# Building a weight table in 32 slots in place of 48, ahead of a dense expert pass

## The edit

The build's 64 groups are spread over 32 slots, two in every slot (513 to 544), and everything that is counted from `DENSE_AT` comes 16 slots sooner: it is 548 and no longer 564, and the dense steps stand in slots 548 to 746. The routed slots stay 0 to 767, and the number of groups, steps, buffers and bytes stays.

```diff
 BUILD_AT = MIX_AT[LAST] + FAST_STEPS["blocks"] + TILES * PERIODS[LAST] + FAST_TAIL["rows"] + 4
-BUILD_SLOTS = 48
+BUILD_SLOTS = 32
 DENSE_AT = BUILD_AT + BUILD_SLOTS + 7
 DENSE_LAG = 2
 DENSE_SLOTS = 200
```

## What the kernel has to compute

```python
fv, fi = lax.top_k(cand, K)
eidx = jnp.take_along_axis(cidx, fi, axis=-1)      # 128 tokens x 8 heads x 16 experts
g = jax.nn.softmax(fv, axis=-1)
ue = expert_u[eidx]
ve = expert_v[eidx]
act = gelu(jnp.einsum('td,thkd->thk', xt, ue))
return jnp.einsum('thk,thkd->td', (g * act), ve)
```

## Where the time went without the edit

| | before |
|---|---|
| median of three runs | 3098.28 us (3096.65 to 3100.13) |
| the profiled execution, its own time | 3102.96 us |
| its span | 3101.4 us |
| PE busy | 2620.7 us, 85% |
| DVE busy | 2137.8 us, 69% |
| ACT busy | 802.4 us, 26% |
| POOL busy | 1621.3 us, 52% |
| DMA moved | 1071.75 MB, mean 346 GB/s |

### Profiler output for the unedited kernel

The page is one execution under the profiler, slowest core; times in us unless marked ns, Lnnn a source line. Parts: engine busy times, 40 slices in busy tenths (PEclk is TensorE's granted clock), DMA queues, the critical chain, the costliest instruction groups (busy, mean ns, idle before and its releaser), DMA issues.

```text
span 3101.4 us, 36389 instructions
## 1 busy us (share of the span) xinstructions
PE 2620.7 (85%) x12372; PEld 1662.7 (54%) x12372; DVE 2137.8 (69%) x5237; ACT 802.4 (26%) x1766; POOL 1621.3 (52%) x1567
## 2 busy tenths in 40 slices
PE   8999998866877767778687787667999999999998
PEld 6898744323444344444354443445666666666664
DVE  5451646457989879887988887774677755565556
ACT  2231213212323223232243243783111101000001
POOL 0000356577666666655656567665445554455544
PEclk9999999977887878988798798778999999999999
DMA  7103689799999999998989999999999999999998
GB/s 260 49 29 140 229 317 345 282 409 364 382 408 370 397 379 381 385 360 322 403 336 386 353 376 388 393 361 403 371 372 378 383 402 402 403 401 401 402 399 303
DMA packets 338896, 1071.75 MB, mean 346 GB/s; under 512 B 33876, under 2 KB 74136, under 8 KB 337688
## 3 DMA queue, kind: packets, MB, share of 16 engines
q0 software_dynamic: 221184, 805.40, 67.3%
q1 hardware_dynamic: 117528, 264.01, 22.8%
HBM read 1029.03 MB, written 40.26 MB: 345 GB/s over the span
## 4 chain that ended last, share of the span: by engine, by line
PE 55%; DVE 17%; DMA 12%; issue 5%; POOL 5%; ACT 4%; SPq 1%; DVEq 0%; ACTq 0%; POOLq 0%
PE bank L2209 20%; PE xs L2209 15%; PE xs_ahead L2209 14%; DVE work L2021 6%; PE acc L2209 6%; DMA weights<-u_blocks 4%; DMA work<-expert_u,chosen 4%; POOL work L1276 3%; POOL work L1256 3%; DMA work<-expert_v,idx_v 2%; DVE work L1673 2%; DVE work L1681 2%; ACT work L1296 1%; DVE rest L1905 1%; DMA out<-y 1%
## 5 line engine op out<-in xcount | busy, mean ns | idle before, releaser
L1256 POOL DMA_INDIRECT work<-expert_u,chosen x716 | 771.9, 1078 | 837.1 <-DVE dots L2021 351.8
L1276 POOL DMA_INDIRECT work<-expert_v,idx_v x516 | 518.6, 1005 | 399.8 <-PE acc L2209 260.3
L2021 DVE CUSTOM_DVE_ANT_0 work<-work,xs 128x1024 f32<-128x1024 f32 x418 | 506.4, 1216 | 62.4 <-DMA work<-expert_u,chosen 51.4
L2209 PE MATMUL xs_ahead<-work 64*128 64x128 f32 (+3 forms) x1746 | 426.1, 402 | 91.1 <-ACT weights L1296 41.2
L2209 PE MATMUL bank<-weights 128*128 128x256 f32 x2016 | 465.8, 385 | 22.8 <-DMA weights<-u_blocks 22.8
L2021 DVE CUSTOM_DVE_ANT_0 work<-work 128x1024 f32<-128x1024 f32 x298 | 364.1, 1223 | 162.2 <-DMA work<-expert_u,chosen 159.1
L2209 PEld LDWEIGHTS bank<-weights 128*128 128x128 f32 x2016 | 388.6, 193 | 130.6 <-issue 54.4
L2209 PE MATMUL acc<-work,lw 128*32 128x512 f32 x2064 | 338.7, 716 | 91.7 <-DMA work<-expert_v,idx_v 89.4
L2209 PEld LDWEIGHTS xs_ahead<-work 128*128 128x128 f32 (+1 forms) x1746 | 261.9, 214 | 245.2 <-issue 199.4
L1673 DVE TENSOR_TENSOR work<-work,weights 128x256 f32<-128x256 f32 x128 | 54.5, 426 | 371.3 <-ACT work L1544 294.7
L2209 PE MATMUL bank<-weights,n2T 128*128 128x256 f32 x1024 | 265.5, 418 | 23.6 <-ACT lw L1296 22.1
(11 more groups left out here) (281 smaller groups left out, 3516.2 us busy)
## 6 DMA issues: line engine op xcount, KB each, us to landing
work<-expert_v SPq DMA_DIRECT2D x128, 512.0 KB, 13.7
weights<-u_blocks SPq DMA_DIRECT2D x126, 512.0 KB, 14.6
work<-kv_dram SPq DMA_DIRECT2D x72, 256.0 KB, 6.2
weights<-w_dram SPq DMA_DIRECT2D x32, 512.0 KB, 20.2
w_dram<-weights SPq DMA_DIRECT2D x7, 2048.0 KB, 11.0
weights<-w_in SPq DMA_DIRECT2D x6, 2048.0 KB, 19.3
work<-expert_u,chosen POOLq DMA_INDIRECT x716, 8.6
mix_dram<-work SPq DMA_DIRECT2D x34, 256.0 KB, 3.3
```

Source lines behind the costliest of these rows:

```text
L1256: pool.indirect_dma_start(out=slot(s), out_offset=None, in_=expert_u, in_offset=bass.IndirectOffsetOnAxis(ap=chosen[:, G % PICKED_HEADS, k ...
L1276: pool.indirect_dma_start(out=slot(s), out_offset=None, in_=expert_v, in_offset=bass.IndirectOffsetOnAxis(ap=picks, axis=0)).then_inc(v_la ...
L2021: nc.vector.tensor_tensor_reduce(slot(s), slot(s), rows, 1.0, 0.0, ALU.mult, ALU.add, dots[:, d:d + 1]).then_inc(dotted, 1)
L2209: return nc.tensor.matmul(out_, lhsT, rhs, start=start, stop=stop, skip_group_check=True)
```

## Forecast, written ahead of the run

It took the table build as bound by a chain between engines, the dense pass by TensorE and DMA together. Sum: 3098 + 60 (build) + 40 (bare slots) - 10 (seam) = 3188 us, between 3135 and 3222.

## Timing with the edit

Run time went up by 2.9%.

The changed kernel took 3188.34 us (median of four runs, 3183.6 to 3193.91), the kernel before on the same chip 3097.47 us (3095.18 to 3100.13). The ratio is 1.0287, with a 95% interval of 1.0271 to 1.0303: 2.9% slower.

The account below looks back on a forecast made before the run.

Parts of the forecast that it names:

- the dense pass: The 128 dense steps in 200 slots: their own gathers, TensorE's products and the length were to stay unchanged.
- the seam: Between build and dense pass: with less gather traffic, last table store and first dense loads land some 10 us sooner.
- the build's term: Table build: 32 slots with two groups each take about 238 us, 60 us more than before.
- the bare slots: Behind the dense pass: sixteen slots of gathers, dots and adds with nothing beside them, about 40 us.
- The loop over a pair: Table build: ScalarE scales both new groups, then copies the two old ones, closing a loop of 7.4 to 7.6 us a slot.
- TensorE's two products: Table build: the products of two groups on TensorE, taken as 3.91 us within each slot's loop.
- The build before: The unchanged kernel's 64 groups in 48 slots, read as 1936.85 to 2114.67, 178 us or 2.8 us a group.
- The way to the other side: Rival: gather traffic and ScalarE pace the build, about 130 us; bare slots give back less, 3085 us; faster had chance 0.04.

## Afterwards

### Why the prediction was right, and what in it missed

The prediction was a sum: 60 us more for the build, 40 us for sixteen bare slots behind the dense pass, 10 us back at the seam between build and dense pass, the dense pass unchanged: 3188 us. The measured 3188.34 us agrees in direction and in total, and the loop that lengthens the build is the one that was described. That the total fits to the microsecond is luck: the build's term was 24 us too large (35.8 for 60), and the bare slots (45.7 for 40), the dense pass (9.4 for 0), the seam (8.1 back for 10) and the time ahead of the build (4.1 for 0) were together 21 us too small.

**The main cause.** The change takes sixteen routed slots out of the build, and the build, which should have become shorter, became 35.8 us longer (184.1 to 219.9), because with two groups in every slot ScalarE's order closes a loop over the pair. The slots taken out had to run with nothing beside them behind the dense pass, for 45.7 us. With ScalarE's order turned to copy, scale, copy, scale, and nothing else changed, the build fell to 156.4 us and the kernel from 3188.34 to 3121.62 us (the two ran on different chips, on which the kernel before took 3097.47 and 3104.01 us; in ratios to it, from 1.0287 to 1.0065). So about three quarters of the loss hang on the order of these instructions. The other cost is the bare tail, which the turned order leaves at 77.0 us. Made by itself in the kernel before, by ending the dense steps sixteen slots sooner, it lengthened the tail from 31.9 to 76.9 us and the kernel from 3104.01 to 3131.51 us. What the turned order would give the kernel before was not tried.

**The loop over a pair: right in kind, too large.** The prediction put it at 7.4 to 7.6 us a slot. Many slots took just that (7.38 us in the chain). But the mean was 219.9 / 32 = 6.9 us. The term that was mis-sized is TensorE's two products, taken as 3.91 us. They took 3.77 us at a granted clock of 0.50, which is the lower of its two levels, 1.2 GHz, and less where the clock rose to 2.4 GHz in the meantime. Two pairs in the chain of the changed kernel, and the same two by busy time (window, length, PE, PEld, DVE, ACT, POOL, granted clock, DMA share, GB/s):

```profile
2017.15 2.65 PE xs_ahead L2209 x16
...
2023.41 3.77 PE xs_ahead L2209 x16
```

```profile
2017.20:2019.80 2.60, 2.58 (x16) 2.28 (x16) 1.23 (x1) 0.91 (x2) 0.94 (x1) 0.73 0.71 200
...
2023.40:2027.10 3.70, 3.69 (x16) 3.46 (x16) 1.22 (x1) 1.09 (x3) 0.94 (x1) 0.50 0.84 282
```

The two shortest pairs of this stretch follow other work of TensorE: it summed gathered rows from 2007.5 to 2009.7 us; the pair behind them took 2.02 us, the next 2.65, the one after that 3.77 again. From the timeline:

```profile
2011.22 2.02 PE L2209 MATMUL xs_ahead<-work 128*128 128x128 f32 x16 [1.50 <-ACT weights L1296]
```

One measured pair, 3.91 us, had been taken for all.

**The build before was read too short.** It was taken from the first long scaling in the chain, 1936.85 us, to the last long piece of copying, 2114.67 us, for 178 us in all. The first compare had started at 1935.6, and the last table store was issued only at 2119.7, behind one more scaling, product and copy, so the build was 184.1 us. These 6 us, and 18 us from the loop (238 foreseen, 219.9 measured), make the 60 us into 35.8.

**The bare slots: near in size, on another engine.** They were forecast as 40 us, by VectorE at 2.34 us a slot or the DMA at 2.6, and cost 45.7 us. VectorE's pace came as forecast: sixteen more dots at a measured 2.39 us (20 of them in 3111.5 to 3156.9) are 38 us. But VectorE did not set the end of the tail. The chain of waits runs over GpSimd from 3121 to 3167 us, in which it issued 30 gathers, 1.54 us each, so two a slot take 3.1 us, more than VectorE's 2.4. The last gather started 12.6 us behind the last gelu before and 56.4 us after, 43.8 us later, and its rows of `expert_v` landed only at 3175.3. The term left out was GpSimd's pace at gathers. In the kernel before with only the dense steps ending sixteen slots sooner, the chain of the tail ran over GpSimd too.

**The dense pass was held to be unchanged; it took 9.4 us more.** The step that failed is the claim that what TensorE does in it stays the same. Four sums of gathered rows, of slots that stood in the build before, came into it. TensorE's busy time on `acc` in the dense pass, from its first product that waited for `u_blocks` to the last gelu (window, length, PE, PEld, DVE, ACT, granted clock, DMA share, GB/s), first before, then after:

```profile
2149.40:3069.50 920.10, 5.77 (x48) 1.25 (x48) 1.22 (x1) 0.00 (x0) 0.99 1.02 392
```

```profile
2182.80:3110.80 928.00, 13.47 (x112) 2.92 (x112) 1.22 (x1) 0.00 (x0) 0.99 1.01 388
```

That is 7.7 us more, and these windows differ by 7.9. The other 1.6 us stand at the start of the pass, in the wait for `u_blocks`. With the changed kernel's steps in 216 slots the pass took 27.7 us more still; with 184 slots in the kernel before it took 25.8 us less, 6.1 of them in that first wait. So its length hangs on the gathers beside it as well as on TensorE. The DMA moved 392 GB/s over it before and 394 with 216 slots. The Trainium skill, page "DMA: Bandwidth & Descriptors", section "Specifications", gives 435 GB/s as the fabric's ceiling; the trace agrees in that no dense pass came above it, and 394 is 91% of it.

**The seam: right for the store, not for the loads.** It was forecast that the last table store and the first dense loads land some 10 us sooner. From the issue of the last store to the first gelu 8.1 us came back (17.3 to 9.2), as the last part of the store took 8.29 us in the chain after and 15.92 before. The piece of the chain behind it, the wait for `u_blocks`, took 14.58 us after and 13.41 before. That the store was quicker because the slow build left the DMA idle fits the DMA's share of 0.67 in the build (0.96 before), but was not tried by itself.

**The way to the other side did not come.** It had the build paced by gather traffic and ScalarE, at about 130 us. Its own price, 2.3 us of ScalarE a group, makes 147 us for 64 groups and not 130. ScalarE alone did come to pace it, at 156.4 us, but only once its order was turned round; and even then the kernel was slower than before (1.0065), as the bare slots cost more than the 28 us that the build saved.

### What to carry to other kernels

When work is packed tighter in slots, write down which instruction of the old slot each engine does after which of the new one: with two buffers, all instructions of one kind first and then all of the next turns a pipeline into a loop over every buffer, and the right order was worth 2.2% of the kernel here. Before slots are taken from a stage, ask what then runs beside them: sixteen slots of gathers cost 46 us bare and 20 to 28 us inside a dense pass in which the DMA moved 382 to 394 GB/s. Price the bare slots on every engine that has work in them, the one that issues the gathers too. A total that comes out right is not yet a proof of its terms; the account by stretches shows what cancelled.

### What the runs showed of the hardware that was not expected

In the build TensorE, used for two short products a slot, ran them at a granted clock of 0.50 in one pair (3.77 us) and 0.73 in another (2.65 us), a spread of 1.1 us in a loop of 7.4. Over 130 us of the build the mean granted clock was 0.77 before, 0.71 after and 0.81 with ScalarE's order turned round.

GpSimd's pace at gathers can set the end of a stretch. In the tail nearly every gather followed the one before by its own time and a gap of 0.30 us: 0.94 us most often, near 1.96 us about every third time. From GpSimd's timeline of the changed kernel:

```profile
3127.20 0.94 POOL L1276 DMA_INDIRECT weights<-expert_v,chosen  x1 [0.30 <-issue]
3128.45 1.96 POOL L1256 DMA_INDIRECT weights<-expert_u,chosen  x1 [0.30 <-issue]
```

Each brings 128 rows of 4 KB, 0.52 MB, and over the stretch from 3121 to 3167 us the DMA moved 335 GB/s, where it moved 388 in the dense pass. Whether GpSimd alone sets this pace is not shown: the DMA engines' busy share was 0.9 and more in that stretch, and earlier in the same kernel, from 609.9 to 622.1 us, ten gathers in a row took 0.94 us each with gaps of 0.30, 1.24 us a gather. What makes every third one of the tail twice as long was not tried.
